# Gates for two heads at a time, an earlier start of the second table's rows, and a new planned order in a one-core layer stack

## The edit

The gates of layer 0's block 0 are made in two parts, heads 0 and 1 after the second head, heads 2 and 3 after the fourth. In the first chunk's list of tiles the v tiles begin after 20 u tiles instead of 28 (LAG 5 instead of 7); the other chunks keep 7. All planned times and corrections are replaced. Among them are the times of SyncE's first loads: with its correction, the load of x's blocks 2 and 3 goes from 150 - 30.83 to 150 - 145.75, and the first two kept weight tiles from T_MIX_A[0] - 40 - 22.75 (180.6) to T_MIX_A[0] - 40 - 181.64 (5.7). The first dot product of the experts is planned at T_X[0][0] - 4.63 = 312.2 before and T_X[0][0] + 2.17 = 327.0 after.

```diff
-        yield t_sel(l, b, 4) - 0.3
-        e.wait_ge(*slV.at("g1", l, b))
-        table(e, "exp")
-        gb = gate[:, b, :].rearrange("p (a b) -> p a b", a=4)
-        e.do.activation(gb, gb, ACT.Exp).then_inc(*slA.put("g", l, b))
+            for lo, hi in gated(l, b):
+                if hi == hh + 1:
+                    yield t_sel(l, b, hi) - 0.3
+                    e.wait_ge(*slV.at("g1", l, b, lo))
+                    table(e, "exp")
+                    gb = gate[:, b, 16 * lo:16 * hi]
+                    e.do.activation(gb, gb, ACT.Exp).then_inc(*slA.put("g", l, b, lo))
+
+    def gated(l, b):
+
+        return ((0, 2), (2, 4)) if (l, b) == (0, 0) else ((0, 4),)
...
-        gb = gate[:, b, :].rearrange("p (a b) -> p a b", a=4)
-        e.wait_ge(*slV.now())
-        e.do.tensor_tensor(gb, b16, bc(b16[:, :, 0:1], 4, 16), ALU.subtract).then_inc(*slV.put("g1", l, b))
-        yield t_sel(l, b, 4) - 0.3
-        e.wait_ge(*slA.at("g", l, b))
...
+            for lo, hi in gated(l, b):
+                if hi != hh + 1:
+                    continue
+                n, gp = hi - lo, gm[:, lo:hi]
+                gb = gate[:, b, 16 * lo:16 * hi].rearrange("p (a b) -> p a b", a=n)
+                e.wait_ge(*slV.now())
+                e.do.tensor_tensor(gb, b16[:, lo:hi], bc(b16[:, lo:hi, 0:1], n, 16), ALU.subtract).then_inc(*slV.put("g1", l, b, lo))
+                yield t_sel(l, b, hi) - 0.3
+                e.wait_ge(*slA.at("g", l, b, lo))
...
-    LAG = 7
+    LAGS = (5, 7, 7, 7)
 
     sequence = []
-    for blocks in CHUNKS_A:
+    for LAG, blocks in zip(LAGS, CHUNKS_A + CHUNKS_C):
...
-        e.wait_ge(*slV.at("gate", l, b))
+        e.wait_ge(*gate_of(l, b, hh))
...
-    T_MIX_A = [243.389, 260.997, 544.503, 550.503]
+    T_MIX_A = [227.389, 260.997, 552.503, 558.503]
...
-            [6.52], [-5.5], [12.42], [-35.25], [-72.8], [25.3], [43.86], [-38.61], [0, -16, -30.83], [3.27, 3.52, 3.77, 4.02, 2.83, 3.08,
+            [14.02], [-.48], [-7.73], [-70.57], [-82.02], [-136.43], [27.6], [-60.52], [0, -16, -145.75], [3.27, 3.52, 3.77, 4.02, 2.83,
...
-              -39.81, -39.7, -38.17, -38.95, -39.73, -40.51, -39.86, -40.68], [], [-22.75, -22.5, -22.25], [-72.19, 23.92],
+              -38.81, -38.7, -38.86, -39.42, -40.24, -40.8, -41.36], [], [-181.64, -181.39, -37.87], [-199.12, -20.63], [-70.6, -1.74],
```

More of the change, by code:

```diff
@@ L420, in layer_stack_kernel @@
     PT1 = 2.0
-    T_X = [[316.81, 371.913, 409.524, 427.535, 466.431, 528.221, 566.011, 637.801, 679.591], [695.291, 732.731, 748.171, 793.611, 839.051, 884.491, 930.931, 976.371, 1021.811], [1061.061, 1104.501, 1149.941, 1195.371, 1240.821, 1286.261, 1330.691, 1392.131, 1439.571], [1437.061, 1486.141, 1541.231, 1607.321, 1643.411, 1676.501, 1724.69, 1783.28, 1854.983]]
-    T_HG = [[63.0, 80.0, 97.0, 114.0, 131.0, 148.0, 165.0, 182.0], [334.43, 367.76, 378.96, 414.96, 416.96, 438.56, 460.881, 500.881]]
@@ L423, in layer_stack_kernel @@
-    T_MIX_A = [243.389, 260.997, 544.503, 550.503]
-    T_PQ = [[[284.83, 292.03, 303.23, 308.43], [576.501, 583.701, 590.901, 598.101]], [[894.801, 932.001, 911.201, 917.401], [1330.241, 1353.441, 1360.641, 1367.841]]]
-    T_KV = [[705.701, 721.511, 737.321, 753.121, 768.931, 754.741], [1077.241, 1093.051, 1108.851, 1124.661, 1140.471, 1156.281]]
-    T_ATT = [[759.301, 763.701, 768.101, 772.501, 778.901, 781.301, 769.701, 790.101], [803.601, 808.001, 812.401, 816.801, 821.201, 825.601, 830.001, 834.401], [1160.241, 1167.241, 1174.241, 1181.241, 1188.241, 1195.241, 1202.241, 1209.241], [1222.241, 1229.241, 1236.241, 1243.241, 1250.241, 1257.241, 1264.241, 1271.241]]
@@ L427, in layer_stack_kernel @@
-    T_MIX_C = [846.201, 859.701, 1230.238, 1294.238]
-    T_S = [[[293.57, 306.57, 317.57, 328.57, 354.786], [366.522, 362.922, 371.922, 383.622, 391.722], [588.501, 600.501, 642.501, 654.501, 666.501], [712.501, 725.461, 738.421, 751.381, 764.341]], [[913.201, 924.721, 936.241, 947.761, 959.281], [970.241, 981.281, 992.321, 1003.361, 1014.401], [1360.241, 1371.281, 1384.321, 1393.361, 1388.401], [1468.241, 1480.241, 1492.241, 1542.241, 1540.241]]]
+    T_X = [[324.81, 379.913, 417.524, 435.535, 474.431, 536.221, 574.011, 645.801, 687.591], [703.291, 740.731, 756.171, 801.611, 847.051, 892.491, 968.931, 1014.371, 1059.811], [1099.061, 1142.501, 1187.941, 1233.371, 1278.821, 1324.261, 1368.691, 1430.131, 1477.571], [1475.061, 1532.141, 1579.231, 1645.321, 1681.411, 1714.501, 1762.69, 1813.28, 1876.983]]
@@ new lines, in layer_stack_kernel @@
+    T_HG = [[63.0, 80.0, 97.0, 114.0, 131.0, 148.0, 165.0, 182.0], [342.43, 375.76, 386.96, 422.96, 424.96, 446.56, 468.881, 508.881]]
+    T_MIX_A = [227.389, 260.997, 552.503, 558.503]
+    T_PQ = [[[292.83, 300.03, 311.23, 316.43], [584.501, 591.701, 596.901, 606.101]], [[902.801, 970.001, 949.201, 955.401], [1368.241, 1391.441, 1398.641, 1405.841]]]
+    T_KV = [[713.701, 729.511, 745.321, 761.121, 776.931, 762.741], [1115.241, 1131.051, 1146.851, 1162.661, 1178.471, 1194.281]]
+    T_ATT = [[767.301, 771.701, 776.101, 780.501, 786.901, 789.301, 761.701, 798.101], [811.601, 816.001, 820.401, 824.801, 829.201, 833.601, 838.001, 842.401], [1198.241, 1205.241, 1212.241, 1219.241, 1226.241, 1233.241, 1240.241, 1247.241], [1260.241, 1267.241, 1274.241, 1281.241, 1288.241, 1295.241, 1302.241, 1309.241]]
@@ L429, in layer_stack_kernel @@
+    T_MIX_C = [854.201, 867.701, 1268.238, 1332.238]
+    T_S = [[[301.57, 314.57, 325.57, 336.57, 362.786], [374.522, 370.922, 379.922, 391.622, 399.722], [596.501, 608.501, 650.501, 662.501, 674.501], [720.501, 733.461, 746.421, 759.381, 756.341]], [[951.201, 962.721, 974.241, 985.761, 997.281], [1008.241, 1049.281, 1030.321, 1041.361, 1052.401], [1398.241, 1409.281, 1422.321, 1431.361, 1426.401], [1506.241, 1518.241, 1530.241, 1580.241, 1578.241]]]
     LATE_T = 3.5
@@ L431, in layer_stack_kernel @@
     LATE_W = [[12.0, 12.0, 12.0, 12.0], [12.0, 12.0, 12.0, 12.0]]
[L432 to L446, removed]
+    T_N_A1 = [38.0, 48.0, 326.908, 327.728]
@@ new lines, in layer_stack_kernel @@
+    T_N_A2 = [277.309, 265.968, 566.503, 573.503]
+    T_N_C1 = [700.801, 710.701, 1099.238, 1104.238]
+    T_N_C2 = [876.201, 886.801, 1288.238, 1353.238]
+    T_ROWS = [[320.228, 324.638, 648.503, 683.247], [993.056, 1070.056, 1433.056, 1481.056]]
+    T_E0 = 1473.056
+    T_GS = 1525.056
+    T_N_E = [1533.451, 1549.451, 1793.941, 1887.873]
+    T_PREP = [1561.451, 1808.151, 1905.562]
+    T_HEADS = [[1584.451, 1594.451, 1612.451, 1630.451], [1845.052, 1852.5, 1858.086, 1867.396], [1933.267, 1941.744, 1949.968, 1957.643]]
@@ L447, in layer_stack_kernel @@
+    T_REST = [1640.451, 1876.701, 1967.604]
+    T_CHOICE = [1566.451, 1600.451, 1845.978, 1914.734]
+    T_SPARSE = [[1649.451, 1669.451, 1673.451, 1677.451], [1725.451, 1729.451, 1735.451, 1740.451], [1886.947, 1888.559, 1894.18, 1897.792], [1996.962, 2002.006, 2007.07, 2012.114]]
+    T_DELTA = [1643.451, 1703.451, 1878.563, 1968.251]
+    T_FINISH = [1743.451, 1787.451, 1925.422, 2041.985]
     LATE = [
         [
-            [-400, 1.8, 1.36, 11.54, 11.51, 8.82, 17.1, 10.05, 3.11, -3.94, -9.63, -8.67, -1.3, .9, -1.09, 5.66], [42, 72.3, 71.76],
@@ L450, in layer_stack_kernel @@
-            [60.12], [7.3], [-9.76], [13.47], [-18.83, -16.38, -13.93, -11.38, -10, -4.72, -5.71, -1.28, 1.42],
-            [-11.93, -7.15, -4.84, -1.53, 2.36, 5.62, 4.63, 7.04, 7.97], [.43, 2.23, 5.5, 7.04, 6.89, 9.19, 8.19, 10.6, 11.29],
[13 rows of a table removed]
-            [-7.66, -7.23, -6.53, .21, 13.29, 18.44, 17.7, 20.51, 20], [9.75, 14.98, 15.41, 15.94, 43.68, 52.29, 51.54, 55.36, 61.41],
[9 rows of a table removed]
-            [94.26, 99.35, 99.12], [-6.82, -4.25], [83.54, 83.65], [64.81, 75.61], [52, 51.46], [-5.18, .14], [81.01, 81.12],
[46 rows of a table removed]
-        ],
@@ L523, in layer_stack_kernel @@
-        [
-            [4.5, 8.98, -13.73, -2.37], [7.75, 8.42], [3.99], [42.1, 72.26, 74.17], [7.51], [-4.51], [13.41],
-            [-18.3, -17.16, -15.85, -15.96, -15.24, -13.71, -10.84, -8.52, -5.54, -3.58, 1.61],
-            [-11.4, -10.24, -6.62, -6.46, -2.62, -1.09, -.78, 3.84, 4.8, 5.1, 8.53],
-            [.96, 3.02, 3.57, 4.27, 7.01, 9.56, 9.88, 8.36, 8.54, 8.93, 12.37],
[9 rows of a table removed]
-            [106.97, 105.41, 104.06], [104.63, 114.64, 112.66], [103.81, 111.25, 121.95], [-7.36, -.95], [-23.38, -10.88], [-5.08, -6.12],
[16 rows of a table removed]
-            [-6.87, -4.04], [78.18, 85.91], [51.66, 51.12], [-5.24, .35], [80.96, 81.33], [41.59, 40.23],
[38 rows of a table removed]
-        ],
@@ L594, in layer_stack_kernel @@
-        [
[6 rows of a table removed]
-              -46.4, -47.22], [.1, 4.29], [8.27, 5.38, 11.85, 10.99, 42.77, 41.9, 41.74, 41.51, 71.48], [161.92], [62.75],
-            [-17.24, -16.93, -15.51, -15.97, -17.35, -10.5, -8.18, -5.21, -5.43, -1.53, 2.84],
-            [-10.32, -10.01, -6.27, -6.47, -2.62, .06, 5.08, 5.32, 5.3, 6.96, 9.38],
[6 rows of a table removed]
```

(68 more changed lines are left out.)

## What the kernel has to compute

```python
def peer_ffn(xn, w_q, subkeys, u, v):
    ...
    sc = jnp.einsum('thpd,hpnd->thpn', qr, subkeys).astype(jnp.float32)
    s1, i1 = lax.top_k(sc[:, :, 0], PEER_TOPK)
    s2, i2 = lax.top_k(sc[:, :, 1], PEER_TOPK)
    cand = (s1[..., :, None] + s2[..., None, :]).reshape(t, PEER_HEADS, PEER_TOPK * PEER_TOPK)
    best, flat = lax.top_k(cand, PEER_TOPK)
    ...
    gates = jax.nn.softmax(best, axis=-1).reshape(nb, PEER_TOKEN_BLOCK, PEER_HEADS * PEER_TOPK)
    def block(args):
        xc, ec, gc = args
        hid = jnp.einsum('cd,ced->ce', xc, jnp.take(u, ec, axis=0)).astype(jnp.float32)
        w = (gc * jax.nn.gelu(hid, approximate=False)).astype(xc.dtype)
        return jnp.einsum('ce,ced->cd', w, jnp.take(v, ec, axis=0))
```

## Where the time went without the edit

| | before |
|---|---|
| time, median of 3 | 2225.33 us |
| profiled execution: its time, its span | 2233.46 us, 2231.5 us |
| TensorE busy | 1873.9 us (84%) |
| VectorE busy | 1475.9 us (66%) |
| GpSimd busy | 1127.9 us (51%) |
| ScalarE busy | 727.1 us (33%) |
| moved by DMA | 774.85 MB, mean 347 GB/s |
| mean granted TensorE clock | 0.91 |

### Its profile

One profiled execution on the slowest core, in us unless ns is written; L12 is line 12 of the kernel. 1 busy time (PEld: TensorE's weight loads), 2 busy tenths in 40 slices (PEclk: granted clock), 3 DMA queues, 4 the chain that ended last, 5 costly groups with the idle time before them and its releaser, 6 DMA issues.

```text
span 2231.5 us, 28299 instructions
## 1 busy us (share of the span) xinstructions
PE 1873.9 (84%) x10272; PEld 1238.6 (56%) x10272; DVE 1475.9 (66%) x3734; ACT 727.1 (33%) x1882; POOL 1127.9 (51%) x1028
## 2 busy tenths in 40 slices
PE   6999885789897687888678999866299989899998
PEld 3788574567553264545126566421176656578786
DVE  1388688856558766557886366587778678475563
ACT  3566123336321112321021143111125433255262
POOL 0000045575666766677776577676865667530000
PEclk8999897799898898999788999987699999999999
DMA  9998778799999999999999999999999999993460
GB/s 390 378 407 352 305 258 312 261 394 363 398 380 348 378 375 393 399 388 395 377 402 409 391 379 377 403 367 406 331 403 378 371 388 351 352 408 127 152 235 10
DMA packets 213459, 774.85 MB, mean 347 GB/s; under 512 B 23868, under 2 KB 24776, under 8 KB 213320
## 3 DMA queue, kind: packets, MB, share of 16 engines
q0 software_dynamic: 147456, 536.94, 63.0%
q1 hardware_dynamic: 65864, 236.11, 27.1%
HBM read 770.80 MB, written 2.16 MB: 346 GB/s over the span
## 4 chain that ended last, share of the span: by engine, by line
PE 39%; POOL 20%; DMA 19%; DVE 12%; issue 8%; ACT 3%; SPq 0%; DVEq 0%; POOLq 0%; ACTq 0%
POOL gat L1530 20%; PE ps L772 15%; DMA gat<-in_peer_v_dram,idxv 10%; DMA gat<-in_peer_u_dram,idx 7%; PE ps L1637 6%; DVE gat L1549 3%; PE ps L1290 2%; PE ps L1705 2%; PE ps L1068 2%; PE ps L1088 2%; PE ps L2755 1%; DVE ws L2162 1%; DVE ws L2160 1%; PE ps L876 1%; DMA row<-in_cc_dram 1%
## 5 line engine op out<-in xcount | busy, mean ns | idle before, releaser
L1549 DVE CUSTOM_DVE_ANT_0 gat<-gat,X 128x1024 f32<-128x1024 f32 x512 | 616.3, 1223 | 321.4 <-DMA gat<-in_peer_u_dram,idx 316.6
L1530 POOL DMA_INDIRECT gat<-in_peer_u_dram,idx x512 | 575.1, 1123 | 472.1 <-DVE ws L1382 294.1
L1530 POOL DMA_INDIRECT gat<-in_peer_v_dram,idxv x512 | 552.6, 1079 | 397.0 <-PE ps L1637 213.8
L772 PE MATMUL ps<-hn,wbuf 128*128 128x256 f32 (+1 forms) x2976 | 591.1, 356 | 39.6 <-DVE ws L1207 11.2
L772 PEld LDWEIGHTS ps<-hn,wbuf 128*128 128x128 f32 x2976 | 503.8, 197 | 126.2 <-issue 42.9
L1637 PE MATMUL ps<-gat,spread 128*32 128x512 f32 x2048 | 425.5, 658 | 111.6 <-DMA gat<-in_peer_v_dram,idxv 104.3
L1637 PEld LDWEIGHTS ps<-gat,spread 128*32 128x32 f32 x2048 | 81.5, 115 | 379.1 <-DMA gat<-in_peer_v_dram,idxv 219.9
L1290 PE MATMUL ps<-wbuf,oT 128*128 128x512 f32 x208 | 95.1, 611 | 2.7 <-DVE oT L1266 2.3
L1157 ACT ACTIVATE ws<-ws 128x16 f32<-128x16 f32 (+6 forms) x224 | 77.2, 347 | 35.3 <-DVE ws L1224 29.1
L916 DVE CUSTOM_DVE_ANT_0 gat<-gat,row 128x1024 f32<-128x1024 f32 x64 | 76.2, 1219 | 8.7 <-DMA gat<-in_ada_dram 4.6
L772 PE MATMUL ps<-ws,wbuf 128*128 128x256 f32 x256 | 60.8, 401 | 14.0 <-DVE ws L1015 14.0
(11 more groups left out here) (371 smaller groups left out, 2626.3 us busy)
## 6 DMA issues: line engine op xcount, KB each, us to landing
wbuf<-in_win_dram SPq DMA_DIRECT2D x160, 512.0 KB, 8.4
gat<-in_ada_dram SPq DMA_DIRECT2D x120, 512.0 KB, 12.6
wbuf<-in_wout_dram SPq DMA_DIRECT2D x34, 512.0 KB, 6.2
wbuf<-in_pq_dram SPq DMA_DIRECT2D x32, 512.0 KB, 8.6
wbuf<-in_kvw_dram SPq DMA_DIRECT2D x32, 512.0 KB, 8.4
gat<-in_kvada_dram SPq DMA_DIRECT2D x16, 512.0 KB, 14.4
gat<-in_peer_u_dram,idx POOLq DMA_INDIRECT x512, 7.6
gat<-in_peer_v_dram,idxv POOLq DMA_INDIRECT x512, 7.7
```

Of the source, the lines that this page charges most:

```text
L772: i = e.do.matmul(psum, wview(name, g, kc // 2, turn)[:, kc % 2, m * P:m * P + P], src[:, kc, :], start=kc == 0, stop=kc == KC - 1)
L1530: e.do.indirect_dma_start(gat[g][:, :], None, t["peer_" + kind], bass.IndirectOffsetOnAxis(at, 0)).then_inc(*ldg[g].put(kind, l, b, *unit))
L1549: e.do.tensor_tensor_reduce(g[:, :], g[:, :], X[b % 2][:, :], 1.0, 0.0, ALU.mult, ALU.add, hid[:, e_ // 16 % 2, e_ % 16:e_ % 16 + 1]).then ...
```

## Timing with the edit

Slower: a run takes 1.1% more time than it did.

The changed kernel takes 2254.2 us (median of 10 runs, 2239.9 to 2263.54) against 2227.27 us before (median of 10, 2220.74 to 2239.21). The ratio is 1.0108, with a 95% interval of 1.0079 to 1.0137: slower by 27 us by the medians, by 24 us by the ratio. The profiled execution took 2255.54 us, with a span of 2253.7 us and a mean granted clock of 0.91, as before. Each trace is of one execution: the one before, of 2233.46 us, lies 6 us above its median.

The account below looks back on a forecast made before the run. The prediction took DMA to bound the kernel from about 430 us to the last gather. It summed 2225 minus 10 (idle DMA time used) plus 5 (early loads) to 2220 us, range 2198 to 2246.

Parts of the forecast that it names:

- earlier v tiles: First block, before about 430 us: v tiles ahead of u tiles use 8 to 12 us of idle DMA time.
- earlier loads at the start: SyncE's 2 MB of x and weights, moved to 4 to 6 us where the DMA is full, cost about 5 us.
- The other new orders: All remaining changes of order, no place named: worth a few us, either way, with no term in the sum.
- The DMA sets the time from about 430 us: To the last gather, DMA share 1.00 at 389 GB/s: win by filling idle DMA time, lose by starting the stream later.
- The strongest other side: Early loads hold the first block back by 15 us, v tiles win little: 2237 us; slower was given 0.35.

## Afterwards

### Why the prediction was wrong

The forecast was 2220 us, from 10 us won by earlier v tiles, 5 us lost by earlier loads at the start, and "The other new orders should be worth a few us, either way". That last sentence is the step that failed. **The new planned order is the main cause of the slowdown**: with the new list and gates kept, and only three parts of the order changed (the opening and the last 64 gathers as before, six of TensorE's v products in the first chunk set earlier), the kernel took 2232.74 us instead of 2254.2, so 21 of the 27 us came back. By the ratios, each against its own runs of the kernel before, it was 0.76 of 1.08%, about 17 of 24 us. The six products were set to new places, not to their old ones: that part shows what a better order gives with this list.

Point by point:

- *The DMA sets the time from about 430 us, so the change can lose only by starting the stream later.* The stream of gathers did set the time: the last gather started 25.8 us later than before (2022.1 against 1996.3), and the span of the profiled execution is 22.2 us longer. But it started only 2.7 us later. I took a DMA share of 1.00 between 1000 and 1400 us for the whole stretch, and so gave no price to a change of TensorE's order. A gather needs a free buffer of the ring of 11, and TensorE frees the v buffers. New holes opened where it fell behind: the DMA share at 470 us fell from 1.00 to 0.68, and GpSimd's waits for TensorE rose by 28.1 us over the run, to 248.8, 25.0 of them in the first chunk and the last 64 gathers. Between 1000 and 1400 us these waits were 40.1 us before and 41.4 after, beside a share of 1.00 both times.
- *The v tiles fill 8 to 12 us of idle DMA time.* The filling came: the stream was 14.8 us ahead at gather 48. It was 8.7 us behind at gather 96. VectorE stopped the stream for less time (waits for its dot products 64.2 to 52.6 us), and TensorE's place in its own order took over: a v product whose tiles had landed at 460.0 us ran at 472.8, behind pieces of the HGRN mixer that themselves waited for VectorE, and GpSimd stood for 11.7 us. Moving that product and five like it one to four places earlier on TensorE brought the end of the first chunk's gathers from 757.8 to 751.4 us. With all three parts of the order changed, the stream was 18.3 us ahead of the kernel before at gather 48, but only 2.4 us at gather 256: even then the 8 to 12 us were not kept.
- *The early loads cost about 5 us.* A cost was there and smaller: the first gather was 2.7 us later, 297.2 against 294.5, and 294.5 again with the order of the opening put back together with the two other parts. Of that order the loads are only a part, and they were not run by themselves.
- *The strongest other side: the start held back by 15 us, 2237 us.* The side was right and the mechanism wrong. The planned times in the tables are positions, not forecasts of the start: the experts' first dot product, planned at 312 and 327 us, started at 304.4 and 307.3 on the chip.
- *Not priced at all: the tail, the last 64 gathers.* There the new order puts projections of the second block ahead of a v product: it ran 13.2 us after its tiles had landed, against 1.8 us in the kernel before, and GpSimd's longest wait was 17.8 us. The 64 gathers took 130.8 us instead of 120.5; with the old order put back in the tail alone 120.0, and the last gather started 8.1 us sooner, while the kernel took 2249.35 us, a time that cannot be told from the changed kernel's.

The Trainium skill says in "PSUM — Partial Sum Buffer", section "Engine vs sequencer instructions", that matmuls start and complete in program order. The trace agrees: the v product at 472.8 us ran after everything planned ahead of it, though its inputs had been there for 12.9 us.

List and order are not separate costs. The new list with the old order took 2324.33 us, and the old list with the new order 2276.21, both worse than the two together. With the old order the earlier v tiles hold ring buffers until TensorE's unmoved products reach them (336.3 us of waits); with the old list the new order makes GpSimd wait for VectorE instead (110.1 us). So the new order did fit its list; it fitted worse than the old order fitted the old one.

What stays open is how the time won back divides among the three parts. In the kernel with all three, gather 256 started 12.6 us sooner than in the changed kernel and the last 64 gathers took 11.0 us less; changed singly, the tail and the six products moved the last gather by 8.1 and 2.2 us, and a stretch that no edit touched scattered by some 7 us between executions. The gates were never split without the new list, so what they alone do is not shown. Also open are the last 0.3% (0.04% to 0.59%) to the kernel before.

### What to carry to other kernels

When gathers go through a ring of buffers, look at what frees each buffer, not only at the DMA share, and look in every stretch: a share of 1.00 over 400 us said nothing of the stretches in which TensorE fell behind and the share dropped to 0.68. A change that moves when tiles arrive must move their consumers in the other engines' orders too; put the short product that frees buffers ahead of long independent work as soon as its tiles have landed. Price a new instruction order by the stretches in which the ring's consumer falls behind, and never as "a few us either way".

### What the runs showed of the hardware

In the changed kernel the rate of a full DMA went with its share: 409 GB/s at 1.03 while weights were loaded (20 to 40 and 120 to 160 us) and also in the gathers from 490 to 510 us, and 391 GB/s at 1.00 from 1000 to 1400 us. These windows show no difference between the loads and the gathers.
